# A decoder trunk on eight cores: weight steps loaded in two halves from two queues, with a new head, tail and row pitch

**Profiler page.** How to read it: one execution, slowest core, us unless ns; L and a number is a source line. 1 busy time by engine, 2 the same in 40 slices (tenths; PEclk the granted TensorE clock), 3 DMA queues, 4 the chain that set the end, 5 groups by cost and what they waited for, 6 DMA issues and landing times.

```text
span 373.7 us, 3692 instructions; the slowest of 8 cores (369.1 to 373.7 us)
## 1 busy us (share of the span) xinstructions
PE 306.9 (82%) x1378; PEld 167.2 (45%) x1378; DVE 248.2 (66%) x214; ACT 207.7 (56%) x230; POOL 2.1 (1%) x8
## 2 busy tenths in 40 slices
PE   0466559999999999745989976599999999989983
PEld 0011227665665666211546631354555555555541
DVE  2002527886877787311857898878988787768764
ACT  1063146775666666122477434495867777666653
POOL 0000000000000000000000000000000000000000
PEclk9998869999999999995899998999999999999998
DMA  7999999999999999999999999999999999999921
GB/s 183 332 333 329 338 345 338 353 339 340 345 306 338 347 340 340 344 345 349 340 330 333 349 337 331 331 350 331 348 340 335 345 346 339 326 351 336 292 101 32
DMA packets 18167, 119.67 MB, mean 320 GB/s; under 512 B 2199, under 2 KB 2327, under 8 KB 4070
## 3 DMA queue, kind: packets, MB, share of 16 engines
q1 hardware_dynamic: 17954, 119.07, 94.5%
q0 software_dynamic: 112, 0.22, 0.2%
q10 hardware_dynamic: 84, 0.15, 0.1%
HBM read 118.97 MB, written 0.52 MB: 320 GB/s over the span
## 4 chain that ended last, share of the span: by engine, by line
DMA 62%; PE 21%; DVE 8%; ACT 6%; issue 1%; SPq 1%; ACTq 0%
DMA w_raw<-stream 62%; DVE w_lo L813 6%; PE main L394 5%; ACT w_hi L607 5%; PE main L386 3%; PE main L389 3%; PE acc L394 2%; PE acc L386 2%; PE acc L389 2%; PE main L426 1%; SPq L366 1%; DVE taps L919 1%; DVE scaled L905 1%; PE acc L484 0%; PE acc L479 0%
## 5 line engine op out<-in xcount | busy, mean ns | idle before, releaser
L813 DVE TENSOR_TENSOR w_lo<-w_raw,w_hi 128x2048 fp32r<-128x2048 f32 x74 | 169.2, 2291 | 56.8 <-ACT w_hi L607 56.4
L607 ACT ACTIVATE w_hi<-w_raw 128x2048 fp32r<-128x2048 f32 x74 | 141.3, 1914 | 62.5 <-DMA w_raw<-stream 62.3
L386 PE MATMUL main<-w_hi,hm_hi 128*102 128x512 f32 (+1 forms) x200 | 80.1, 401 | 5.5 <-ACT w_hi L607 5.3
L389 PE MATMUL main<-w_hi,hm_lo 128*102 128x512 f32 (+1 forms) x200 | 79.3, 397 | 0.0
L426 PE MATMUL main<-w_raw,cond 128*32 128x512 f32 x288 | 45.6, 729 | 33.5 <-DMA w_raw<-stream 33.5
L394 PE MATMUL main<-w_lo,hm_hi 128*102 128x512 f32 (+1 forms) x200 | 56.9, 406 | 3.7 <-DVE w_lo L813 3.1
L386 PEld LDWEIGHTS main<-w_hi,hm_hi 128*102 128x102 f32 (+1 forms) x200 | 31.5, 157 | 25.5 <-issue 10.9
L394 PEld LDWEIGHTS main<-w_lo,hm_hi 128*102 128x102 f32 (+1 forms) x200 | 28.1, 155 | 29.8 <-DVE w_lo L813 20.5
L830 DVE SCALAR_TENSOR_TENSOR cond_rows<-main,con,cond_hi 128x512 fp32r<-128x512 f32 x18 | 13.5, 748 | 39.0 <-ACT cond_hi L690 39.0
L389 PEld LDWEIGHTS main<-w_hi,hm_lo 128*102 128x102 f32 (+1 forms) x200 | 31.6, 158 | 13.9
L690 ACT ACTIVATE cond_hi<-main 128x512 fp32r<-128x512 f32 x18 | 10.6, 590 | 37.7 <-PE main L426 37.7
(11 more groups left out here) (97 smaller groups left out, 217.1 us busy)
## 6 DMA issues: line engine op xcount, KB each, us to landing
w_raw<-stream SPq DMA_DIRECT2D x110, 1024.0 KB, 22.9
w_raw<-stream SPq DMA_DIRECT2D x8, 256.0 KB, 18.7
x<-x_in SPq DMA_DIRECT2D x1, 448.0 KB, 13.1
con<-consts SPq DMA_DIRECT2D x1, 310.5 KB, 5.6
rows_raw<-row_vectors SPq DMA_DIRECT2D x1, 256.0 KB, 4.0
wp<-w_pool SPq DMA_DIRECT2D x1, 256.0 KB, 29.1
y_out<-hm SPq DMA_DIRECT2D x1, 144.0 KB
y_out<-hm ACTq DMA_DIRECT2D x1, 144.0 KB
```

Of the source, the lines that this page charges most:

```text
L386: nc.tensor.matmul(out[c], x_hi[kk], hi[:, kk, cols], start=start and kk == 0, stop=False)
L389: nc.tensor.matmul(out[c], x_lo[kk], hi[:, kk, cols], start=False, stop=False)
L607: nc.scalar.activation(w_hi[:, n % HI_SLOTS], w_raw[:, i % RAW_SLOTS], ACT.Copy).then_inc(w_hi_ready, 1)
L813: nc.vector.tensor_tensor(w_lo[:, i % RAW_SLOTS], w_raw[:, i % RAW_SLOTS], w_hi[:, n % HI_SLOTS].bitcast(F32), ALU.subtract).then_inc(w_lo ...
```

**Timings so far.**

- time, median of 3 (lowest to highest): 375.27 us (374.09 to 376.93)
- time of the profiled execution: 375.51 us
- its span (slowest core, of 369.1 to 373.7): 373.7 us
- PE / DVE / ACT busy: 306.9 / 248.2 / 207.7 us
- HBM read: 118.97 MB, 320 GB/s over the span
- chain that ended last: DMA 62%, PE 21%, DVE 8%, ACT 6%

**Reference program.**

```python
def _layer(x, c, ...):                          # 64 prompt tokens + 8 sample tokens per core, float32
    mod = (silu(c) @ w_ada + b_ada).reshape(bsz, 9, 1, 1024)       # "ada" steps
    sh1, sc1, gt1, shm, scm, gtm, sh2, sc2, gt2 = mod[:, 0], ..., mod[:, 8]
    x = x + 0.5 * gt1 * swiglu(rmsnorm(x, g_ffn1) * (1 + sc1) + sh1, w_ffn1_up, w_ffn1_down)
    hm = rmsnorm(x, g_mix) * (1 + scm) + shm
    a, g, u_pool = split(hm @ w_in)                                # "in" steps
    v = silu(layernorm(depthwise_causal_conv(concat[conv_prev, a * sigmoid(g)], w_dw)))
    p = pool_mix(concat[pool_prev, u_pool], w_pool, pool_scale)
    x = x + gtm * (concat[v, p] @ w_out)                           # "out" steps
    x = x + 0.5 * gt2 * swiglu(rmsnorm(x, g_ffn2) * (1 + sc2) + sh2, w_ffn2_up, w_ffn2_down)
    return x
y = rmsnorm(x, g_final)                         # 1024 channels, feed-forward width 2816
```

**Change tried.** From the tenth step on each step is loaded by two transfers of 64 partitions, the lower by SyncE, the upper by ScalarE's queue behind its splits; both count on one semaphore. In HBM the rows of a step lie 8448 B apart in place of 8192 B. The loads of `vec` and `rows_raw` go to ScalarE's queue, that of `con` behind step 0, and `con` and `rows_raw` shrink. The last modulation column is moved up around down 8, which is quartered too but loaded as one step. The convolution's turn becomes transposes with a scaled halo copy. In the mixer five dummy matmuls stand behind three of the modulation steps (`stay_awake`).

```diff
+STEP_PITCH = STEP_N + 64
@@ stream_steps, ffn
             if j >= 2:
+                if f and j == FF_UNITS - 1:
+                    out.append(between[0])
                 out.append(("down", f, j - 2))
-        return out + between + [("down", f, FF_UNITS - 2), ("down", f, FF_UNITS - 1)]
+        return out + between[f:] + [("down", f, FF_UNITS - 2), ("down", f, FF_UNITS - 1)]
-QUARTERED = (("down", 1, FF_UNITS - 2), ("down", 1, FF_UNITS - 1))
+QUARTERED = tuple(("down", 1, FF_UNITS - n) for n in (3, 2, 1))
+LOADED_WHOLE = 1
+AWAKE_AT = {AT["ada", 6, 1, 1]: 2 * COLS, AT["ada", 7, 0, 1]: 2 * COLS + 1, AT["ada", 7, 1, 1]: 3 * COLS}
-REST_ROW = 64
+REST_ROW = 32
+ROW_PARTS = 2 * REST_ROW
-C_PERM = C_WINDOWS + GROUPS * KEPT
-C_IDENT = C_PERM + TOKENS
+C_IDENT = C_WINDOWS + GROUPS * KEPT
 C_HAND_OUT = C_IDENT + TOKENS
-C_REST = C_HAND_OUT + TOKENS
+C_REST = C_HAND_OUT + 2
+C_HALO = C_REST + 1
...
         def quarter_split(n, c):
-            return n == 0 or c == 0
+            return n < len(QUARTERED) - 1 or c == 0
+        def landed_count(i):
+            return 16 + 32 * (i // RAW_SLOTS)
@@ sync
-            sync.dma_start(vec[:], vectors).then_inc(vec_in, 16)
-            sync.dma_start(rows_raw[:], row_vectors).then_inc(rows_in, 16)
-            sync.dma_start(con[:], consts).then_inc(con_in, 16)
             for i in range(N_STEPS):
+                if i == 1:
+                    sync.dma_start(con[:], consts).then_inc(con_in, 16)
...
-                if STEPS[i] in QUARTERED:
+                if STEPS[i] in QUARTERED[LOADED_WHOLE:]:
...
-                    sync.dma_start(w_raw[:, i % RAW_SLOTS], stream[i]).then_inc(raw_ready[i % RAW_SLOTS], 16)
+                    rows = P if i < RAW_SLOTS else P // 2
+                    sync.dma_start(w_raw[0:rows, i % RAW_SLOTS], stream[i, 0:rows, 0:STEP_N]).then_inc(
+                        raw_ready[i % RAW_SLOTS], 16)
@@ tensor
+                if i in AWAKE_AT:
+                    stay_awake(AWAKE_AT[i], 5)
-                if step in (("ada", 3, 0, 1), ("down", 1, FF_UNITS - 3)):
-                    turn_hidden(0 if kind == "ada" else 1, FF_UNITS - 1)
+                if step in (("ada", 3, 0, 1), ("ada", 8, 1, 0)):
+                    turn_hidden(int(step[1] == 8), FF_UNITS - 1)
...
@@ scalar
+            def load_upper_half(i):
+                if RAW_SLOTS <= i < AT[QUARTERED[LOADED_WHOLE]]:
+                    act.wait_ge(step_done, i - RAW_SLOTS + 1)
+                    act.dma_start(w_raw[P // 2:, i % RAW_SLOTS], stream[i, P // 2:, 0:STEP_N]).then_inc(
+                        raw_ready[i % RAW_SLOTS], 16)
+            act.dma_start(vec[:], vectors).then_inc(vec_in, 16)
+            act.dma_start(rows_raw[0:ROW_PARTS], row_vectors).then_inc(rows_in, 16)
...
-                if step in QUARTERED:
+                if step in (QUARTERED[0], QUARTERED[2]):
                     hi_quarters(QUARTERED.index(step))
-                    if step == QUARTERED[0]:
-                        copy_mod(N_MOD - 1, COLS - 1)
+                if step == QUARTERED[1]:
+                    hi_quarters(1, [0])
+                    hi_cond_rows(i - 1, N_MOD - 1, COLS - 1)
+                    hi_quarters(1, [1])
+                if step == QUARTERED[2]:
+                    copy_mod(N_MOD - 1, COLS - 1)
...
                 if i != LAYER_NORM_AT - 1:
                     split_to(i + LEAD + 1)
+                load_upper_half(i + RAW_SLOTS - 1)
@@ stream_of
-    out = np.empty((N_STEPS, P, STEP_N), np.float32)
+    out = np.zeros((N_STEPS, P, STEP_PITCH), np.float32)
...
```

More of the change, by code:

```diff
@@ L101 @@
 LAST_OF_FFN1, LAST_OF_MIXER = AT["down", 0, FF_UNITS - 1], AT["out", len(OUT_PAIRS) - 1]
-LAST_ADA = AT["ada", N_MOD - 1, COLS - 1, 1]
 LATE_UNITS = ((5, 0), (6, 0), (6, 1), (7, 0), (7, 1), (8, 0))
-HANDED_OUT = {i + (2 if step[1:3] in LATE_UNITS else i != LAST_ADA): step[1:3]
+HANDED_OUT = {i + (2 if step[1:3] in LATE_UNITS else 1): step[1:3]
               for i, step in enumerate(STEPS) if step[0] == "ada" and step[3] == 1}
 ROWS_LO_AT = {i + (step[1:3] == (6, 0)): step[1:3] for i, step in enumerate(STEPS) if step[0] == "ada" and step[3] == 1}
-TAKEN_UP = {i + is_split(i): unit for i, unit in HANDED_OUT.items() if i != LAST_ADA}
+TAKEN_UP = {i + is_split(i): unit for i, unit in HANDED_OUT.items() if unit != (N_MOD - 1, COLS - 1)}
 SPLIT_STEPS = [i for i in range(N_STEPS) if is_split(i)]
@@ L160 @@
 C_WINDOWS = C_ONEHOT + ROWS
-C_PERM = C_WINDOWS + GROUPS * KEPT
-C_IDENT = C_PERM + TOKENS
+C_IDENT = C_WINDOWS + GROUPS * KEPT
 C_HAND_OUT = C_IDENT + TOKENS
-C_REST = C_HAND_OUT + TOKENS
-C_ALL = C_REST + 1
+C_REST = C_HAND_OUT + 2
+C_HALO = C_REST + 1
+C_ALL = C_HALO + 1
+ROWS_PARTS_READY = 7
 COND_ROWS = 4
@@ L295, in quarter_split, with quarter_landed @@
         def quarter_split(n, c):
-            return n == 0 or c == 0
+            return n < len(QUARTERED) - 1 or c == 0
+        def quarter_landed(n, c, k):
+            if n < LOADED_WHOLE:
+                i = AT[QUARTERED[n]]
+                return raw_ready[i % RAW_SLOTS], landed_count(i)
+            return quarter_ready[n][2 * c + k], 16
         def quarter(n, c, k):
@@ L328, in turn_released @@
         def turn_released(n):
-            special = {T_CONV: (ext_ready, 2), T_POOL: (pooled_ready, 1), T_POOL_MIX: (pool_mix_ready, GROUPS),
+            special = {T_CONV: (ext_ready, 3), T_POOL: (pooled_ready, 1), T_POOL_MIX: (pool_mix_ready, GROUPS),
                        T_MEAN: (centred, 1), T_VAR: (ln_std, 1)}
@@ L422, in ada_step @@
                 raw = i % RAW_SLOTS
-                pe.wait_ge(raw_ready[raw], 16 * (i // RAW_SLOTS + 1))
+                pe.wait_ge(raw_ready[raw], landed_count(i))
                 w = by_k(w_raw, raw, KH)
@@ L433, in hand_out_mod @@
                 if u == 0:
-                    pe.wait_ge(rows_ready, 4)
+                    pe.wait_ge(rows_ready, ROWS_PARTS_READY)
                     pe.wait_ge(con_in, 16)
@@ L481, in down_in_quarters @@
                         else:
-                            pe.wait_ge(quarter_ready[n][2 * c + k], 16)
+                            pe.wait_ge(*quarter_landed(n, c, k))
                             pe.wait_ge(hid_whole_ready, 1)
@@ L525, in turn_hidden, with turn_tokens @@
                 ins.then_inc(turn_done, 1)
-            def turn_in_order(use, tokens_in):
+            def turn_tokens(use, tokens_in):
                 free_turn(use)
@@ L531, in turn_in_order @@
                 for c in range(CHUNKS):
-                    ins = nc.tensor.matmul(out[:, c], tokens_in[0:TOKENS, c * P:(c + 1) * P],
-                                           con[0:TOKENS, C_PERM:C_PERM + TOKENS], start=True, stop=True)
+                    ins = nc.tensor.transpose(out[:, c], tokens_in[0:TOKENS, c * P:(c + 1) * P],
+                                              con[0:TOKENS, C_IDENT:C_IDENT + TOKENS])
                 ins.then_inc(turn_done, 1)
@@ L573, in _ @@
                     turn_norm(TURN_NORM_AT[i])
-                if step in (("ada", 3, 0, 1), ("down", 1, FF_UNITS - 3)):
-                    turn_hidden(0 if kind == "ada" else 1, FF_UNITS - 1)
+                if step in (("ada", 3, 0, 1), ("ada", 8, 1, 0)):
+                    turn_hidden(int(step[1] == 8), FF_UNITS - 1)
                 if i == CONV_T_AT:
                     pe.wait_ge(u_ready, 1)
-                    turn_in_order(T_CONV, u_tok)
+                    turn_tokens(T_CONV, u_tok)
                 if i == POOL_T_AT:
@@ L603, in split_hi @@
                 n = SPLIT_NO[i]
-                act.wait_ge(raw_ready[i % RAW_SLOTS], 16 * (i // RAW_SLOTS + 1))
+                act.wait_ge(raw_ready[i % RAW_SLOTS], landed_count(i))
                 if n >= HI_SLOTS:
@@ L607, in split_hi, with hi_quarters @@
                 nc.scalar.activation(w_hi[:, n % HI_SLOTS], w_raw[:, i % RAW_SLOTS], ACT.Copy).then_inc(w_hi_ready, 1)
-            def hi_quarters(n):
+            def hi_quarters(n, halves=range(COLS)):
                 act.wait_ge(step_done, SPLIT_STEPS[len(SPLIT_STEPS) + n - HI_SLOTS] + 1)
-                for c in range(COLS):
+                for c in halves:
                     for k in range(2):
                         if quarter_split(n, c):
-                            act.wait_ge(quarter_ready[n][2 * c + k], 16)
+                            act.wait_ge(*quarter_landed(n, c, k))
                             nc.scalar.activation(quarter_of_hi(n, c, k), quarter(n, c, k)[0],
@@ L688, in hi_cond_rows @@
                 act.wait_ge(step_done, i + 1)
-                act.wait_ge(*((cond_rows_lo, u) if u else (rows_ready, 4)))
+                act.wait_ge(*((cond_rows_lo, u) if u else (rows_ready, ROWS_PARTS_READY)))
                 nc.scalar.activation(cond_hi[:], tile_of(STEPS[i]), ACT.Copy).then_inc(cond_rows_hi, 1)
@@ L718, in _ @@
                         root(0)
-                    if h == 1:
+                    if h == 1 and (s, c) != (N_MOD - 1, COLS - 1):
```

(62 more changed lines are left out.)

**Predicted.** The weight stream was taken to bound the kernel: 375.3 us less 2 at the head, 4.5 at the tail and 2.5 for the stream's rate gave 366.3 us; predicted 366, range 357 to 374.

**After the run.** Run time went up by 22.9%.

The changed kernel takes 462.41 us (median of 4, 457.78 to 464.45) against 375.55 us of the kernel before beside it: ratio 1.229, 95% interval 1.221 to 1.237. It is 87 us slower where 9 us less had been forecast.

What follows compares the result with a forecast made beforehand.

Steps and rivals of the forecast that it cites:

- The path that sets the end is the weight stream.: Whole kernel: weight loading sets the end, DMA share 1.00 from 112 to 200 and 300 to 351 us.
- Two queues of half-size transfers may cost 3% of the rate, 10.5 us: Weight stream: twice as many, half as large transfers slow the engines, giving 379.5 us; chance of slower 0.07.
- a small gain within 2.5%: Weight stream's rate, the open term: padded pitch and two queues gain 2.5 us, within plus or minus 2.5%.
- The DMA share of 1.00 means that a late issue finds the engines busy.: Weight stream: about seven steps are queued, so upper halves ScalarE issues one or two steps late cost nothing.
- The padded pitch smooths the stream.: Weight stream: padded row spacing, with two queues, can smooth or disturb it; together credited with 2.5 us.
- Head, 2 us: Kernel start: small loads moved off the first weight load's way, 1.4 us, and fewer constants and rows, 0.7 us.
- Tail, 4.5 us: Kernel end: modulation moved ahead, third step quartered; TensorE ends 3.5 to 5.5 us after landing, not 9.5.
- The slow case: Strongest way to a slower time: a 3% rate loss eats both ends' gains, 379.5 us; chance of slower 0.07.
- Dummy matmuls in the mixer move nothing.: Mixer: added matmuls only hold the clock up, already 0.94 and 1.00, so they should change nothing.

**Why the prediction was wrong.**

The main cause: from the tenth step on (all but the last two) each load goes to partitions 0 to 63 or to 64 to 127, and with such halves under way the 16 DMA engines, though never idle, brought less. Over the steady stretch the stream ran at 266 GB/s in place of 338, and the 105.9 MB of split steps took some 85 us longer. Four variants show it: with every step loaded whole, and all else of the change kept, the kernel took 374.2 us; with even partitions on one queue and odd ones on the other, 377.8 us; with the lower and the upper half of the partitions both on one queue, 505.4 us; with the split alone added to the kernel before, 459.4 us. The changed kernel took 462.4 us.

The Trainium skill, page "SBUF — State Buffer", section "Door 1: The DMA port swizzle", says that bit 6 of the partition number picks between the two DMA ports of a cluster, so that partitions 0 to 63 reach 8 of the 16 ports and 64 to 127 the other 8. By the Trainium skill's table in that section the even partitions touch all 16, and so do the odd ones. The runs agree in part: alternate partitions ran at 336 to 342 GB/s, and neighbouring halves on one queue at 226 to 245 on every core from 40 to 120 us. By the Trainium skill's figure in that section for 8 ports, 27.2 GB/s each, an estimate would be 218 GB/s. The measured rates all lie above that, and later in the run with both halves on one queue six of the eight cores rose above 300 GB/s.

Point by point:

- *"The path that sets the end is the weight stream."* Right: the stream's share of the chain that ended last went from 62% to 81% when it became slower.
- *Two queues of half-size transfers may cost 3% of the rate, 10.5 us; the likeliest is a small gain within 2.5%.* This is the step that failed. It treated the halves as the same work in smaller pieces. The pieces were not the trouble (64 alternate rows on two queues: 377.8 us); the choice of rows was, at 21% of the rate in place of 3%. Neither the 3% nor the gain of 2.5 us had a row behind it. The prediction asked how many transfers and which queue, never which partitions.
- *The DMA share of 1.00 means that a late issue finds the engines busy.* True and no help: the share was 1.02 at 270 GB/s in the changed kernel, and with both halves on one queue 1.02 at 232 GB/s on the slowest core and at 336 on the fastest. A full share says that packets are under way, not how fast they move.
- *The padded pitch smooths the stream.* No: with whole loads and the pitch the stream ran at 338 GB/s from 112 to 200 us and at 337 from 300 to 351, in the kernel before at 340 and 333.
- *Head, 2 us.* Mis-sized. With whole loads the first stream load was issued 1.4 us earlier, but the third, behind the moved load of `con` and that of `x`, only 0.2 us earlier (3.54 us against 3.71), and the stream ended at the same time: in the two microseconds from 357 the DMA share was 0.35, in the kernel before 0.34.
- *Tail, 4.5 us.* Mis-sized: 1.5 us. With whole loads TensorE ended at 365.73 us in place of 367.27, 7.7 us after the stream in place of the 3.5 to 5.5 forecast. The wait through `cond_hi` and `cond_rows` did go, from 1.50 us of idle TensorE to 0.1. But the second half of the last modulation column stood behind the newly quartered step, was done at 358.9 us, and both remaining quartered steps still came after it: 6.8 us, which alone is more than the forecast allowed from the landing on.
- *Small slips.* The slow case adds up to 379.3 us, not 379.5. From 358 us to the end of TensorE's work are 9.3 us, not 9.5. The 16 matmuls at 357.28 us are both steps of the last modulation column, not one. None of this changes the outcome.
- *Dummy matmuls in the mixer move nothing.* Nothing speaks against it, but it was not tried by itself; with all of head, tail, pitch and these together the gain was 0.9%.

What stays open: the ports are the Trainium skill's account. The runs show that it matters which rows go together, not which engine met which at a port. Each row goes from its place in HBM to the partition of the same number, so a choice of rows changes both, and no run parted them. Rows 8448 B apart in place of 8192 move the halves' starts in HBM from 524,288 to 540,672 B apart and left the rate alike (270 and 262 GB/s against 265 and 270), which speaks against the place in HBM without settling it. That some cores with both halves on one queue rose from some 235 to over 300 GB/s may be because some engines then write the lower half while others write the upper; that is argued, not shown. Halves by columns took 386.7 us on one queue (one execution) and 400.3 us on two; of those 12 and 26 us over whole loads the rows of 4 KB are a likely part, since 64 alternate rows of 8 KB in as many transfers cost 3.6 us, but no run changed the row length alone.

**What to carry to other kernels.**

When a load is cut in two, ask of each piece which partitions it reaches: here 0 to 63 and 64 to 127 cost 23% of the time, even and odd cost about nothing in the same number of transfers. Beside the DMA share read GB/s: a share of 1.00 is reached by a slow stream as well as by a fast one. And before crediting a reordered tail, follow on each engine what the moved step now stands behind and what work is left behind it.

**What the runs showed that was not expected.**

- The slowest core can mislead: neighbouring halves took 505.4 us on one queue and 462.4 us on two, yet the median of the eight cores was 451 us on one and 455 us on two.
- With both neighbouring halves of each step on one queue the cores drift apart, from 414.7 to 503.6 us in one execution, where whole loads had 367.9 to 372.1 us. The fastest went from 245 GB/s (80 to 120 us) to 336 (300 to 351 us) at the same DMA share of 1.02.
- Halves by columns were not free: 327 GB/s on two queues and 331 on one from 300 to 351 us, whole loads 337.
